# Threshold updates of the prompt's top-256 bisection: from VectorE and GpSimd in turn to GpSimd alone

### What is the reference?

```python
def dsa_attend(k, v, k_idx, pos_k, rel_bias, n_top, q, q_idx, w_idx, pos_q):
    dots = jnp.einsum('bthd,bsd->bths', q_idx, k_idx).astype(jnp.float32) * (IDX_DIM ** -0.5)
    score = jnp.einsum('bths,bth->bts', jax.nn.relu(dots), w_idx.astype(jnp.float32))
    score = jnp.where(chunk_admissible(pos_q, pos_k)[None], score, -jnp.inf)
    _, sel = lax.top_k(score, n_top)          # n_top = 256
    k_sel, v_sel = gather(k, sel), gather(v, sel)
    logits = jnp.einsum('btkgd,btjkd->btkgj', qg, k_sel).astype(jnp.float32) * (B_HEAD_DIM ** -0.5) + bias
    p = jax.nn.softmax(jnp.where(valid[:, :, None, None, :], logits, -jnp.inf), axis=-1).astype(v.dtype)
    return jnp.einsum('btkgj,btjkd->btkgd', p, v_sel)
```

### Which lines change?

For prompt tiles GpSimd makes the update after every pass, the even ones too; tile S keeps its update on VectorE. In an even pass GpSimd's compare reads VectorE's count instead of ScalarE's. The last update (pass 18) now writes the final threshold on GpSimd, and the mask waits for it there. VectorE's update for a prompt tile was two instructions (L1403, L1407); GpSimd's is three (L1775, L1777, L1781), of which the first waits only for the threshold of this pass, not for its count. The planner gets the new home of the update through `updater` (its `parts` gives an update 0.65 us on DVE and 0.9 us on POOL), so the order of all engines is worked out anew.

```diff
     def updater(it, i):
-        return "POOL" if counters(it, i) == ("ACT",) else "DVE"
+        return "DVE" if i == S else "POOL"
...
         if k == "mask":
-            return [("DVE", ("bu", NITER - 1, s_[1]))]
+            return [(updater(NITER - 1, s_[1]), ("bu", NITER - 1, s_[1]))]
...
         e, n = po.e, bis_split(i)[0]
         po.wait_ge(*at("t", i, it))
         e.tensor_tensor(out=bis[:, 6:7], in0=bis[:, 0:1], in1=wid[:, 1, it:it + 1], op=ALU.add).then_inc(sig("pool_bis", "tw", i, it), 1)
-        po.wait_ge(*at("sgn", i, it))
-        e.tensor_scalar(out=bis[:, 7:8], in0=bis[:, 4:5], scalar1=n - 2.0 * TOPK + 1.0, scalar2=wid[:, 0, it:it + 1], op0=ALU.is_le,
-                        op1=ALU.mult).then_inc(sig("pool_bis", "d", i, it), 1)
+        if counters(it, i) == ("ACT",):
+            po.wait_ge(*at("sgn", i, it))
+            e.tensor_scalar(out=bis[:, 7:8], in0=bis[:, 4:5], scalar1=n - 2.0 * TOPK + 1.0, scalar2=wid[:, 0, it:it + 1], op0=ALU.is_le,
+                            op1=ALU.mult).then_inc(sig("pool_bis", "d", i, it), 1)
+        else:
+            po.wait_ge(*at("c", i, it))
+            e.tensor_scalar(out=bis[:, 7:8], in0=bis[:, 1:2], scalar1=TOPK - 0.5, scalar2=wid[:, 0, it:it + 1], op0=ALU.is_ge,
+                            op1=ALU.mult).then_inc(sig("pool_bis", "d", i, it), 1)
         po.wait_ge(*at("tw", i, it))
         po.wait_ge(*at("d", i, it))
-        e.tensor_tensor(out=bis[:, 0:1], in0=bis[:, 7:8], in1=bis[:, 6:7], op=ALU.add).then_inc(sig("pool_bis", "t", i, it + 1), 1)
+        dst = bis[:, 3:4] if it == NITER - 1 else bis[:, 0:1]
+        e.tensor_tensor(out=dst, in0=bis[:, 7:8], in1=bis[:, 6:7], op=ALU.add).then_inc(sig("pool_bis", "t", i, it + 1), 1)
```

### Where does the old version spend its time?

The page is one execution under the profiler, slowest core; times in us unless marked ns, Lnnn a source line. Parts: engine busy times, 40 slices in busy tenths (PEclk is TensorE's granted clock), DMA queues, the critical chain, the costliest instruction groups (busy, mean ns, idle before and its releaser), DMA issues.

```text
span 1340.5 us, 27735 instructions; the slowest of 8 cores (1333.8 to 1340.5 us)
## 1 busy us (share of the span) xinstructions
PE 981.5 (73%) x7908; PEld 530.0 (40%) x7908; DVE 910.9 (68%) x2200; ACT 972.4 (73%) x1720; POOL 318.5 (24%) x768
## 2 busy tenths in 40 slices
PE   3066640089998978888789788788878888877775
PEld 3032220067775534444344344344444444433332
DVE  1545677733334677788888888888887888887531
ACT  2044757655555667768789789899989899897774
POOL 2374210044441132322222222212121112111100
PEclk9586555599999988889899899999999999999999
DMA  8833120087742120110110110101010001000000
GB/s 229 264 104 102 52 57 0 0 248 218 203 133 71 43 68 9 56 56 23 34 56 20 37 51 7 56 2 56 1 51 7 35 22 51 6 1 17 1 17 16
DMA packets 61715, 83.09 MB, mean 62 GB/s; under 512 B 19200, under 2 KB 39424, under 8 KB 61568
## 3 DMA queue, kind: packets, MB, share of 16 engines
q1 hardware_dynamic: 61568, 81.33, 19.9%
HBM read 68.15 MB, written 13.09 MB: 61 GB/s over the span
## 4 chain that ended last, share of the span: by engine, by line
PE 51%; ACT 18%; issue 13%; DVE 10%; DMA 3%; SPq 2%; POOL 1%; ACTq 0%; DVEq 0%; POOLq 0%
PE psx L786 9%; ACT sb_mb L1659 6%; ACT sb_P L1667 5%; PE psx L880 4%; PE psx L1029 4%; PE psx L982 3%; PE psx L984 3%; PE psx L972 3%; ACT sb_rr L1645 3%; PE psx L1036 3%; PE psx L973 3%; PE psx L901 3%; DMA sb_cf<-w_in 3%; DVE sb_sc L1327 2%; PE psx L1007 2%
## 5 line engine op out<-in xcount | busy, mean ns | idle before, releaser
L1667 ACT ACTIVATE sb_P<-psx 128x512 bf16<-128x512 f32 x676 | 418.0, 625 | 115.1 <-PE psx L958 58.6
L1388 DVE TENSOR_SCALAR_CACHE_REDUCE sb_mb<-sb_sc,sb_bis 128x1664 bf16<-128x1664 f32 (+13 forms) x159 | 243.6, 1533 | 73.7 <-POOL sb_bis L1781 70.7
L1645 ACT ACTIVATE sb_rr<-psx,sb_wabs 128x512 f32<-128x512 f32 (+4 forms) x376 | 251.6, 680 | 34.2 <-PE psx L910 16.1
L1327 DVE SCALAR_TENSOR_TENSOR sb_sc<-sb_rr,sb_wsgn,sb_sc 128x512 f32<-128x512 f32 (+4 forms) x329 | 227.6, 692 | 31.7 <-ACT sb_rr L1645 16.3
L1659 ACT ACTIVATE sb_mb<-sb_sc,sb_bis 128x2464 bf16<-128x2464 f32 (+14 forms) x145 | 212.7, 1467 | 44.0 <-DVE sb_bis L1407 34.5
L786 PE MATMUL psx<-sb_w_in_b,sb_hT 128*128 128x512 bf16 (+2 forms) x800 | 184.4, 377 | 15.4 <-DVE sb_sga L1232 3.6
L1029 PE MATMUL psx<-sb_KA_ckv,sb_P 128*128 128x129 bf16 x1088 | 105.9, 222 | 43.4 <-ACT sb_P L1667 39.6
L901 PE MATMUL psx<-sb_KT,sb_qiT 128*128 128x512 bf16 (+3 forms) x304 | 108.5, 359 | 21.9 <-ACT sb_rr L1645 17.1
L1029 PEld LDWEIGHTS psx<-sb_KA_ckv,sb_P 128*128 128x128 bf16 x1088 | 74.1, 98 | 116.6 <-issue 95.7
L786 PEld LDWEIGHTS psx<-sb_w_in_b,sb_hT 128*128 128x128 bf16 x800 | 77.0, 101 | 99.4 <-issue 37.8
L982 PE MATMUL psx<-sb_qbT,sb_KT 128*128 128x512 bf16 x272 | 107.2, 394 | 9.3 <-DVE sb_mb L1417 5.5
(11 more groups left out here) (236 smaller groups left out, 1852.7 us busy)
## 6 DMA issues: line engine op xcount, KB each, us to landing
sb_xb<-xp SPq DMA_DIRECT2D x32, 512.0 KB, 3.6
y_p<-sb_xb SPq DMA_DIRECT2D x16, 512.0 KB, 2.6
sb_sc<-w_in SPq DMA_DIRECT2D x12, 512.0 KB, 7.6
sb_cf<-c_kidx SPq DMA_DIRECT2D x32, 128.0 KB, 3.2
sb_cf<-c_ckv SPq DMA_DIRECT2D x16, 256.0 KB, 3.2
sb_cf<-c_k SPq DMA_DIRECT2D x16, 256.0 KB, 4.0
sb_cf<-c_v SPq DMA_DIRECT2D x16, 256.0 KB, 5.1
sb_sc<-c_ckv SPq DMA_DIRECT2D x16, 256.0 KB, 3.0
```

The source lines that it names most:

```text
L1327: e.scalar_tensor_tensor(out=dst, in0=rr[no % NRR][:, 0:n], scalar=wsgn[:, h:h + 1], in1=dst, op0=ALU.mult, op1=ALU.add).then_inc(sig("dve ...
L1388: e.tensor_scalar(out=t["mb"][:, 0:nd], in0=t["sc"][:, 0:nd], scalar1=bis[:, 0:1], scalar2=None, op0=ALU.is_ge, op1=ALU.add, accum_out=bis ...
L1645: e.activation(out=rr[no % NRR][:, 0:n], in_=w_bank("dot", key)[:, 0:n], func=AF.Relu, scale=wabs[:, h:h + 1]).then_inc(sig("act_idx", "rr ...
L1667: e.activation(out=Pt[no % 3][0:f["nk"], :], in_=bank(no % 2)[0:f["nk"], :], func=AF.Exp).then_inc(sig("act_att", "P", no), 1)
```

### How fast was the old version?

| | before |
|---|---|
| time, median of 3 runs | 1341.51 us (1339.04 to 1410.52) |
| the profiled execution's own time | 1342.08 us |
| span of that execution, slowest core (core 7) | 1340.5 us |
| busy, share of the span | PE 73%, ACT 73%, DVE 68%, POOL 24% |
| chain that ended last, by engine | PE 51%, ACT 18%, issue 13%, DVE 10%, DMA 3%, POOL 1% |
| L1388, VectorE's counts | x159, 243.6 us busy; idle before them 73.7 us, 70.7 of it until POOL L1781 |
| L1659, ScalarE's counts | x145, 212.7 us busy; idle before them 44.0 us, 34.5 of it until DVE L1407 |
| L1775, first instruction of GpSimd's update | x126, idle before it 286.3 us, 285.1 of it until DVE L1407 |
| L1733, a projection copy of GpSimd | idle before it 31.7 us in 9 waits, the longest 8.2 us |

### What was expected?

No engine alone was taken to bound the kernel from about 470 us on, but the chain between engines. VectorE's 13 us, less a few us for ScalarE, left some 10 us gain: 1331 us, range 1312 to 1353 us.

### Did it help?

The kernel now needs 0.6% less time.

The changed kernel took 1333.63 us (median of 20 runs, 1330.33 to 1379.06), the kernel before 1341.62 us (20 runs beside them): a ratio of 0.994 with a 95% interval of 0.9917 to 0.9962, so 0.6% faster. A few executions in which a die ran slower are left out of every ratio here.

A forecast was written before the change was run, and what follows sets the result against it.

The forecast's parts named there:

- The load taken off VectorE: 140 updates leave VectorE at 0.54 us each, 76 us in all, about 9 us per 100 us from 800 to 900 us.
- The step that failed: Chain lies on VectorE for 10% of 1340 us, 134 us; a tenth less load there shortens it by 13 us.
- The ScalarE term: ScalarE, the busiest engine, loses no work, so a few us of the 13 us gain are given back.
- The latency of a pass: Bisection from count to next count: 1.21 us after VectorE's count, 0.92 us over GpSimd; a pass may win 0.3 us.
- Masks come in time as it is: A faster bisection pass brings nothing, since masks are ready in time; only the chain's time on VectorE can shrink.
- The strongest rival: GpSimd, waiting at compares, delays projection work: 2 us for each of 14 tiles, 1370 us; slower by over 2%: chance 0.06.

### Why the number was right and the reason wrong

**The main cause.** The kernel became 0.6% faster because its planner, told that the updates are GpSimd's, works out another order for all engines, and this order is a better one. That it is so by chance is the best reading, not proof: of four other orders, worked out anew after one figure was changed, three were faster too and one was slower. With the new order kept and the updates left on VectorE it took 1338.24 us, 0.9951 of the kernel before; with the old order kept and the updates moved to GpSimd it took 1348.02 us, 1.003 of it. (The kernel before took 1343.98 us beside these two.)

**The forecast** was 1331 us, with 1312 to 1353 us as its range; measured were 1333.63 us. That it landed so near is luck and no support for its sum, as the relief that the sum rests on is not where the gain came from.

**The load taken off VectorE** was sized well. The prediction had 0.54 us for each of 140 updates, about 9 us in the 100 us from 800 us on; VectorE was busy for 76.82 us there instead of 85.17, so 8.35 us less. The two instructions of an update, put back into the changed kernel as work that nobody reads, came to 59.9 us busy and 16.6 us of their own waits, 76.5 us against the forecast 76.

**The step that failed** is the next one: the chain lies on VectorE for 134 us, a tenth less load shortens that by a tenth, 13 us. With the other engines held in the old order, moving the updates cost 0.3%, which is the relief and what the work costs on GpSimd together. With them held in the new order it was worth about a thousandth: 0.994 with the updates on GpSimd, 0.9951 with the updates on VectorE. The intervals of the two (0.9917 to 0.9962 and 0.9939 to 0.9964) leave room for 0.5% at the very most, against the 1.0% of the 13 us. With the updates on GpSimd and their load on VectorE given back on top it was 0.9944. The chain still lies on VectorE for 10%. A share of the chain says on whom the work waited, not that this engine's other work was in the way. Here VectorE's spare time turned into waits. Before its own counts it stood for 73.7 us in the kernel before and 99.7 us in the changed one; for 103.5 us with the updates moved in the old order, 72.8 us with them back in the new order, and 73.0 us with the load given back.

The Trainium skill, "Perfetto Trace Analysis", section "Identifying the Most-Contended Engine", says to optimize the engine of the highest occupancy first. From 780 us on the trace agrees: ScalarE was the busiest with 474.06 of 540 us on core 3, and 28.5 us less for VectorE in the changed kernel gained next to nothing. Between 460 and 780 us VectorE was the busiest itself (260.96 of 320 us, with TensorE at 259.93 and ScalarE at 252.09), and with the old order kept 17.3 us less for it, and the updates on GpSimd, brought 1.1 us more of ScalarE's work. There the measurement decides: occupancy alone did not tell what relief is worth.

**The ScalarE term**, a few us given back because ScalarE loses no work, had the right reason, but it trimmed a gain that the relief did not bring.

**The latency of a pass.** The prediction expected up to 0.3 us less for a pass, from one example of each kind. Over the 140 even passes of core 3, the time from the end of VectorE's count to the end of the update went from a median of 1.11 us to 1.17 us: GpSimd is no faster there than VectorE was. After ScalarE's count GpSimd's update ended after 0.82 us before and 0.81 us in the changed kernel (medians of 126 passes), so the 0.29 us between the two examples belongs to the count that the update follows, not to the engine that makes it. It mattered little for the sum, which had not counted it.

**"Masks come in time as it is"** did not hold everywhere. On core 3 TensorE stood for 4.23 us before the mask of tile 5 and ran at a granted clock of 0.66 in the 6 us after it; in the changed kernel the same wait was 0.38 us and the clock 1.00. The Trainium skill, "TensorE: Matmul & The Clock Gate", section "What's actually happening", says that TensorE's clock is set by how busy the engine has lately been. This trace agrees: 0.38 us of work in 5 us stood ahead of the 0.66, and 3.31 us of work in 5 us ahead of the 1.00. Over 460 to 780 us the granted clock was 0.940 before and 0.961 after, as a mean of the cores, and 0.930 in the slowest re-worked order. TensorE's waits of more than 1 us there went from 34.5 to 25.5 us on core 3: less standing of TensorE and a higher clock come together, and which share of the gain is the clock's was not separated.

**The strongest rival**, that GpSimd in its fixed order stands before VectorE's counts while projections need it, was priced at 1370 us. It shows in no such size: the changed kernel was faster, and with the old order and the updates moved the loss was 0.3%. Whether that 0.3% is this rival, or a bad place of the updates in GpSimd's order, stays open.

**Known but not priced** was the new order. The description of the change says that the order of all engines is worked out anew, since the diff changes inputs of the planner (an update's engine, and with it 0.9 us in place of 0.65 us and another delay), but the forecast has no term for it. Re-working the order with a single figure changed and no work moved gave 0.9963, 1.0062, 0.9961 and 0.9975. A better forecast would have put this spread of about 0.5% to either side first, and the relief second.

### What carries over to other kernels?

Where a scheduler works out the order, any edit that touches one of its inputs draws a new order, and the draw can be larger than the edit. Test such an edit in two by two: the edit under the old order, and the new order without the edit. Before taking work off an engine, look at what its freed time would turn into; if the same engine already waits for results of a loop that others take part in (73.7 us before the counts here), expect more of that wait rather than a shorter kernel. And a planner whose figures, each changed by 0.1 us, gave 0.3 to 0.4% here, is worth trying with several of them and timing the orders.

### What did the runs show of the hardware?

GpSimd's instructions on 128x1 values took very different times by what VectorE did beside them. Timeline of VectorE and then of GpSimd in the changed kernel, slowest core (start and duration in us). L1388 is VectorE's count, L1782 the compare and L1787 the sum of GpSimd's update:

```profile
881.51 0.08 DVE L1388 DVE_READ_ACCUMULATOR sb_mb<-sb_sc,sb_bis 128x1 f32 x1
881.51 4.17 DVE L1327 SCALAR_TENSOR_TENSOR sb_sc<-sb_rr,sb_wsgn,sb_sc 128x512 f32<-128x512 f32 x5
...
887.92 0.08 DVE L1388 DVE_READ_ACCUMULATOR sb_mb<-sb_sc,sb_bis 128x1 f32 x1
887.92 0.24 DVE L1477 RECIPROCAL sb_rc<-psx 128x4 f32<-128x4 f32 x2
```

```profile
881.77 0.66 POOL L1782 TENSOR_SCALAR sb_bis<-sb_bis,sb_wid 128x1 f32<-128x1 f32 x1 [2.31 <-DVE sb_mb L1388]
882.58 0.59 POOL L1787 TENSOR_TENSOR sb_bis<-sb_bis 128x1 f32<-128x1 f32 x1
...
888.17 0.30 POOL L1782 TENSOR_SCALAR sb_bis<-sb_bis,sb_wid 128x1 f32<-128x1 f32 x1 [1.65 <-DVE sb_mb L1388]
888.62 0.41 POOL L1787 TENSOR_TENSOR sb_bis<-sb_bis 128x1 f32<-128x1 f32 x1
```

Beside VectorE's L1327 (the sum of the index scores), which reads two tensors of SBUF, the compare took 0.66 us and the sum 0.59 us, so that the threshold was ready 1.58 us after the read of the accumulator; where VectorE had only a short reciprocal of a PSUM value to do first, the compare took 0.30 us, and the threshold was ready after 1.03 us. Over the run the compare after VectorE's counts took 475 ns in the mean, with a shortest of 291 ns. On this core 94 of the 266 sums ran while VectorE stood idle, none longer than 0.20 us, and 64 ran beside L1327 alone, at a median of 0.59 us. The Trainium skill, "SBUF — State Buffer", section "SBUF: two separate sides", says that a VectorE instruction with two SBUF inputs and a GpSimd instruction that reads SBUF exclude each other for their whole length. This trace agrees in its direction: 0.66 and 0.59 us beside L1327, 0.30 us without it. A 128x1 update on GpSimd is thus no fixed cost here: it depends on what VectorE does next. With two 128x1 instructions of VectorE put behind each even count, the mean of the sum fell from 301 to 215 ns (slowest cores), and the median time from the end of the count to the end of the update from 1.17 to 0.91 us (core 3).
